# LayerNorm 1 writes the conditioned rows for the experts, and the residual rows are made aside

## The diff under test

The conditioning vectors are stored to DRAM and loaded back as rows. With g' = ln1_g (1 + sc2) and b' = ln1_b (1 + sc2) + sh2, made on VectorE within the last mixer, LayerNorm 1 writes h2 itself, to a buffer of its own. h2 is turned, routed and scattered, so that neither the router's tile nor the expert's rows need the vectors again. ALPHA times x1 is made in place in `tokens` by ScalarE (centre and scale) and GpSimd (times ALPHA ln1_g, plus ALPHA ln1_b). The diagonals, their products and the copies of their results are dropped. Each expert's turned rows are converted straight out of PSUM, in one ScalarE operation and one VectorE subtraction.

```diff
@@ sync, the loads within the last mixer
+                    if not step and j == 4:
+                        sp.wait_ge(ada2_r, 3)
+                        sp.dma_start(ada_rows[0:3].rearrange("c (k p) -> p c k", p=P), ada_c[:, 2:5, :], allow_slow_non_contiguous=True).then_inc(ada_out, 16)
+                    if not step and j == 6:
+                        sp.wait_ge(ada_out, 16)
+                        for dst, src in ((sh2_row, ada_rows[1]), (sc2_row, ada_rows[2]),
+                                         (bc[:, 4], a["ln1_g"][0]), (bc[:, 5], a["ln1_b"][0])):
+                            sp.dma_start(dst, src.partition_broadcast(P)).then_inc(cond_in, 16)
...
             sp.dma_start(w_o[:, 1], w_out[:, :, 512:1024]).then_inc(out_in[1], 16)
+            sp.dma_start(bc[:, 0], ada_rows[0].partition_broadcast(P)).then_inc(g1_in, 16)
+            sp.wait_ge(ada2_r, MIXERS)
+            sp.dma_start(ada_rows[3].rearrange("(k p) -> p k", p=P), ada_c[:, 5, :], allow_slow_non_contiguous=True).then_inc(late_out, 16)
             sp.wait_ge(pj_full, PJ_END)
-            for row, (name, off) in enumerate((("ln1_g", 0), ("ln1_b", 0), ("ln2_g", 0), ("ln2_b", 0))):
+            for row, name in enumerate(("ln1_g", "ln1_b")):
...
-            sp.wait_ge(rows_full, 4)
+            sp.wait_ge(late_out, 16)
+            sp.dma_start(bc[:, 1], ada_rows[3].partition_broadcast(P)).then_inc(g2_in, 16)
             gate_load(0, 0)
...
             up_load(1, 1)
+            sp.wait_ge(x1_r, ST)
+            for row, name in enumerate(("ln2_g", "ln2_b")):
+                sp.dma_start(bc[:, 4 + row], a[name][0].partition_broadcast(P)).then_inc(ln2_in, 16)
             down_load(1, 1)
@@ tensor
-            def rows_of(g):
-                pe.wait_ge(diag_r, KC * g + KC)
-                for j in range(2):
-                    if g:
-                        pe.wait_ge(grow_r, j + 1)
-                    for c in range(4):
-                        mm = pe.matmul(o_ps[j][:, c * P:c * P + P], ones[:], diag[:, 4 * j + c, :], start=True, stop=True)
-                    mm.then_inc(rows_full, 1)
...
-                else:
-                    rows_of(0)
                 out_proj(t, 1)
...
-                else:
-                    rows_of(1)
@@ scalar
+            act.wait_ge(post_in, 16 * 6)
+            for row in (2, 3):
+                act.activation(bc[:, row, :], bc[:, row, :], ACT.Copy, scale=ALPHA).then_inc(alpha_rows, 1)
+            def unit(t):
+                act.wait_ge(shift_r, t + 1)
+                act.activation(tokens[:, t, :], tokens[:, t, :], ACT.Identity, bias=shift[:, t:t + 1],
+                               scale=rstd[:, t:t + 1]).then_inc(unit_r, 1)
             for t in range(ST):
-                for k in range(KC if t < ST - 1 else KC // 2):
-                    if k % 4 == 0:
-                        act.wait_ge(h2t_full, 2 * t + k // 4 + 1)
-                    act.activation(hT[:, k, t * P:t * P + P], tr_ps[k // 4][:, (k % 4) * P:(k % 4) * P + P], ACT.Identity,
-                                   bias=ada_c[:, 3, k:k + 1], scale=ada_c[:, 4, k:k + 1]).then_inc(h2_ready, 1)
+                for j in range(2 if t < ST - 1 else 1):
+                    act.wait_ge(h2t_full, 2 * t + j + 1)
+                    act.activation(hT[:, 4 * j:4 * j + 4, t * P:t * P + P], tr_ps[j][:].rearrange("p (k n) -> p k n", k=4),
+                                   ACT.Copy).then_inc(h2_ready, 1)
+                if t < ST - 1:
+                    unit(t)
                 act.wait_ge(route_full, t + 1)
...
             def h_sel(slot, e):
                 act.wait_ge(selt_full, e + 1)
-                for k in range(KC):
-                    act.activation(hselT[:, k, :], banks[k // 4][:, (k % 4) * P:(k % 4) * P + P], ACT.Identity,
-                                   bias=ada_c[:, 3, k:k + 1], scale=ada_c[:, 4, k:k + 1]).then_inc(hsel_r, 1)
-                act.wait_ge(hsel_r, KC * e + KC)
-                act.activation(hs_hi[slot][:], hselT, ACT.Copy).then_inc(hs_hi_r, 1)
+                act.activation(hs_hi[slot][:].rearrange("p k n -> p (k n)"), pj_both[:].rearrange("p a n -> p (a n)"),
+                               ACT.Copy).then_inc(hs_hi_r, 1)
@@ vector, in the last mixer, step q == 5
+                        dve.wait_ge(cond_in, 64)
+                        for row in (4, 5):
+                            dve.scalar_tensor_tensor(out=bc[:, row, :], in0=sc2_row, scalar=1.0, in1=bc[:, row, :],
+                                                     op0=ALU.add, op1=ALU.mult).then_inc(cond_r, 1)
+                        dve.wait_ge(cond_r, 2)
+                        dve.tensor_tensor(bc[:, 5, :], bc[:, 5, :], sh2_row, ALU.add).then_inc(cond_r, 1)
@@ vector, layer_norm
+                if not turn:
+                    dve.scalar_tensor_tensor(out=h2_rows[:, t, :], in0=tokens[:, t, :], scalar=mv[:, t, 0:1],
+                                             in1=bc[:, 4, :], op0=ALU.subtract, op1=ALU.mult).then_inc(norm_r, 1)
+                    dve.wait_ge(rstd_r, t + 1)
+                    dve.wait_ge(norm_r, t + 1)
+                    dve.scalar_tensor_tensor(out=h2_rows[:, t, :], in0=h2_rows[:, t, :], scalar=rstd[:, t:t + 1],
+                                             in1=bc[:, 5, :], op0=ALU.mult, op1=ALU.add).then_inc(x1_r, 1)
+                    dve.scalar_tensor_tensor(out=shift[:, t:t + 1], in0=mv[:, t, 0:1], scalar=-1.0, in1=rstd[:, t:t + 1],
+                                             op0=ALU.mult, op1=ALU.mult).then_inc(shift_r, 1)
+                    return
@@ vector, behind place(0)
-            for k in range(KC // 2, KC):
-                dve.tensor_scalar(hT[:, k, (ST - 1) * P:S], tr_ps[1][:, (k % 4) * P:(k % 4) * P + P],
-                                  ada_c[:, 4, k:k + 1], ada_c[:, 3, k:k + 1], ALU.mult, ALU.add).then_inc(h2_ready, 1)
+            dve.tensor_copy(hT[:, 4:8, (ST - 1) * P:S], tr_ps[1][:].rearrange("p (k n) -> p k n", k=4)).then_inc(h2_ready, 1)
@@ gpsimd
+            def to_x1(t):
+                if t == 0:
+                    pool.wait_ge(alpha_rows, 2)
+                pool.wait_ge(unit_r, t + 1)
+                pool.tensor_tensor(tokens[:, t, :], tokens[:, t, :], bc[:, 2, :], ALU.mult).then_inc(x1g_r, 1)
+                pool.wait_ge(x1g_r, t + 1)
+                pool.tensor_tensor(tokens[:, t, :], tokens[:, t, :], bc[:, 3, :], ALU.add).then_inc(alpha_r, 1)
             for t in range(ST):
                 root(t, 0)
+                if t:
+                    to_x1(t - 1)
...
             for t in range(ST):
                 scatter(t)
+            to_x1(ST - 1)
...
-                for t in range(ST):
-                    pool.tensor_scalar(tokens[:, t, :], tokens[:, t, :], ALPHA, None, ALU.mult).then_inc(alpha_r, 1)
```

More of the change, by code:

```diff
@@ L87, in build @@
     x_slots = nc.dram_tensor("x_slots", [E * CAP, D], F32, kind="Internal").ap()
+    ada_rows = nc.dram_tensor("ada_rows", [4, D], F32, kind="Internal").ap()
     y_slots = nc.dram_tensor("y_slots", [E * CAP, D], F32, kind="Internal").ap()
@@ L113, in build @@
         work = part(50, 2)
-        diag = part(52, 4).rearrange("p (k n) -> p k n", k=KC)
         ada_acc = part(88, 4)
@@ L154, in build @@
         qiT = bcf[:, 4096:6144].rearrange("p (c n) -> p c n", c=4)
+        kiT_at = -(-nc.sbuf_base // 32) * 32
         kiT = sb("kiT", [P, S])
@@ L168, in build @@
         sel_silu = room[:, 3072:3584]
-        hselT = bcf[:, 2048:3072].rearrange("p (k n) -> p k n", k=KC)
+        h2_rows = nc.alloc_sbuf_tensor_at("h2_rows", [P, ST, D], F32, offset=kiT_at)
+        sc2_row, sh2_row = room[:, 0:1024], room[:, 2048:3072]
         sel_hid = bcf[:, 3072:3584]
@@ L199, in build @@
         rstd = sb("rstd", [P, ST])
+        shift = sb("shift", [P, ST])
         minus_half = sb("minus_half", [P, 1])
@@ L217, in build @@
         one = {n: sb("o_" + n, [P, ST]) for n in ("a", "b")}
-        banks = [ctx.enter_context(nc.psum_tensor(f"bank{i}", [P, 512], F32)) for i in range(2)]
+        pj_both = ctx.enter_context(nc.psum_tensor("pj_both", [P, 2, 512], F32))
+        banks = [pj_both[:, 0], pj_both[:, 1]]
         sc_both = ctx.enter_context(nc.psum_tensor("sc_both", [P, 2, 512], F32))
@@ L251, in build @@
         cols_r = sem("cols_r")
[L252 to L255, removed]
         ada1_s = sem("ada1_s")
@@ L289, in build @@
         ln_step = sem("ln_step")
+        ada_out = sem("ada_out")
+        late_out = sem("late_out")
+        cond_in = sem("cond_in")
+        cond_r = sem("cond_r")
+        g1_in = sem("g1_in")
+        g2_in = sem("g2_in")
+        ln2_in = sem("ln2_in")
+        shift_r = sem("shift_r")
+        alpha_rows = sem("alpha_rows")
+        unit_r = sem("unit_r")
+        x1g_r = sem("x1g_r")
         var_r = sem("var_r")
@@ L313, in build @@
         selt_full = sem("selt_full")
-        hsel_r = sem("hsel_r")
         sel_silu_r = sem("sel_silu_r")
@@ L467, in _ @@
```

(67 more changed lines are left out.)

## What the kernel has to compute

```python
ada = (c @ w_ada[l] + b_ada[l])[:, None, :]
sh1, sc1, g1, sh2, sc2, g2 = jnp.split(ada, N_ADA, axis=-1)
...
y = mixed @ w_out[l]
x = _layer_norm(DN_ALPHA * x + g1 * y, ln1_g[l], ln1_b[l])      # x1

h2 = x * (1.0 + sc2) + sh2                                      # the conditioned rows
y2 = _grouped_moe(h2, w_router, b_router, w_exp_gate[l], w_exp_up[l], w_exp_down[l])
x = _layer_norm(DN_ALPHA * x + g2 * y2, ln2_g[l], ln2_b[l])
```

## Baseline

| | |
|---|---|
| median of 3 runs | 983.55 us (983.11 to 988.09) |
| profiled execution, its own time | 983.94 us |
| its span | 981.7 us |
| mean granted TensorE clock | 0.971 |
| busy: PE / DVE / ACT / POOL | 92% / 57% / 45% / 32% |

### Its profile

The page is one execution under the profiler, slowest core; times in us unless marked ns, Lnnn a source line. Parts: engine busy times, 40 slices in busy tenths (PEclk is TensorE's granted clock), DMA queues, the critical chain, the costliest instruction groups (busy, mean ns, idle before and its releaser), DMA issues.

```text
span 981.7 us, 11987 instructions
## 1 busy us (share of the span) xinstructions
PE 901.9 (92%) x4295; PEld 667.4 (68%) x4295; DVE 556.4 (57%) x948; ACT 436.9 (45%) x710; POOL 310.5 (32%) x182
## 2 busy tenths in 40 slices
PE   4699999999999999999999997899999999999950
PEld 4477677887778777887775557767766776776620
DVE  4537636493447536463344556457757676765527
ACT  1153544425452445335460121475666567566311
POOL 0325253363548452855633103600000000000066
PEclk9899999999999999999999999899999999999985
DMA  9926255365643454337554609479999999999352
GB/s 295 334 97 199 87 188 187 95 174 165 214 147 110 157 198 164 116 91 246 173 193 178 257 1 336 159 272 371 381 387 384 377 391 381 385 382 351 124 183 99
DMA packets 134065, 221.53 MB, mean 226 GB/s; under 512 B 8736, under 2 KB 70516, under 8 KB 133768
## 3 DMA queue, kind: packets, MB, share of 16 engines
q1 hardware_dynamic: 126968, 195.83, 58.1%
q10 hardware_dynamic: 4752, 16.78, 4.3%
q0 software_dynamic: 2304, 8.39, 2.3%
HBM read 206.01 MB, written 23.15 MB: 233 GB/s over the span
## 4 chain that ended last, share of the span: by engine, by line
PE 63%; DVE 12%; issue 10%; POOL 8%; ACT 3%; SPq 3%; DMA 1%; DVEq 0%; POOLq 0%; ACTq 0%
PE bank L901 11%; PE sc_both L875 6%; PE sc_both L873 6%; PE sc_both L874 6%; PE bank L768 6%; PE bank L620 4%; PE bank L622 4%; PE bank L621 4%; DVE arena L1232 2%; POOL arena L1606 2%; DVE best L1230 2%; POOL wlo L1583 2%; PE bank L712 2%; PE bank L741 1%; PE bank L742 1%
## 5 line engine op out<-in xcount | busy, mean ns | idle before, releaser
L1583 POOL TENSOR_TENSOR wlo<-arena,whi 128x1024 fp32r<-128x1024 f32 x64 | 153.6, 2404 | 231.6 <-ACT whi L958 216.8
L620 PE MATMUL bank<-h_hi,whi 128*128 128x512 f32 x448 | 180.0, 402 | 3.1 <-POOL wlo L1583 2.0
L622 PE MATMUL bank<-h_hi,wlo 128*128 128x512 f32 x448 | 174.9, 390 | 0.0
L621 PE MATMUL bank<-h_lo,whi 128*128 128x512 f32 x448 | 174.7, 390 | 0.0
L901 PE MATMUL bank<-arena,bc 128*128 128x512 f32 x256 | 114.3, 600 | 0.8 <-DVE bc L1495 0.8
L1675 POOL DMA_INDIRECT arena<-y_slots,slot_i x8 | 7.7, 957 | 303.4 <-DMA y_slots<-soft 301.5
L620 PEld LDWEIGHTS bank<-h_hi,whi 128*128 128x128 f32 x448 | 84.2, 188 | 24.6 <-issue 6.5
L875 PE MATMUL sc_both<-w_lo,hs_hi 128*128 128x512 f32 x256 | 100.1, 391 | 0.0
L622 PEld LDWEIGHTS bank<-h_hi,wlo 128*128 128x128 f32 x448 | 84.1, 188 | 18.1
L621 PEld LDWEIGHTS bank<-h_lo,whi 128*128 128x128 f32 x448 | 84.3, 188 | 15.8
L1059 ACT ACTIVATE w_hi_u<-arena 128x1024 fp32r<-128x1024 f32 x64 | 62.5, 1048 | 70.9 <-PE sc_both L875 64.0
(11 more groups left out here) (207 smaller groups left out, 1581.7 us busy)
## 6 DMA issues: line engine op xcount, KB each, us to landing
arena<-in_w_exp_gate SPq DMA_DIRECT2D x16, 2048.0 KB, 10.4
arena<-in_w_exp_up SPq DMA_DIRECT2D x16, 2048.0 KB, 10.1
arena<-in_w_exp_down SPq DMA_DIRECT2D x16, 2048.0 KB, 9.9
arena<-in_w_ada SPq DMA_DIRECT2D x48, 512.0 KB, 5.1
arena<-in_w_merge_gate SPq DMA_DIRECT2D x32, 512.0 KB, 3.8
arena<-in_w_in SPq DMA_DIRECT2D x28, 512.0 KB, 4.4
arena<-row_bias SPq DMA_DIRECT2D x16, 640.0 KB, 5.7
x_slots<-in_x SPq DMA_DIRECT2D x16, 512.0 KB, 5.1
```

The costliest lines, as they stand in the source:

```text
L620: pe.matmul(ps[:], whi[:, slot, k, :], h_hi[:, k, :], start=(k == 0), stop=False)
L621: pe.matmul(ps[:], whi[:, slot, k, :], h_lo[:, k, :], start=False, stop=False)
L622: mm = pe.matmul(ps[:], wlo[:, slot, k, :], h_hi[:, k, :], start=False, stop=(k == KC - 1))
L1583: pool.tensor_tensor(wlo[:, slot], raw[:, slot], whi[:, slot].bitcast(F32), ALU.subtract).then_inc(lo_r, 1)
```

## Measured

The kernel needs nearly the same time, 0.3% more.

The changed kernel takes 987.52 us (median of 20 runs) where the kernel before takes 984.79 us beside it: a ratio of 1.003, interval 1.0021 to 1.004. It is slower by some 3 us, where 9.9 us less were forecast.

A forecast was written before the change was run, and what follows sets the result against it. TensorE was taken to set the end where the change acts, and to be the chain without a gap from the third expert; 3.6 + 0.5 + 5.8 = 9.9 us off 983.55 gave 973.8 us, range 970.5 to 979.5.

The forecast's parts named there:

- GpSimd's two passes over tile 2 must end before tile 3's root; it just fits.: LayerNorm behind the last projection: passes of some 2.9 us each; ScalarE can hand the tile over about 8 us before the root.
- the 128x1 step, put at 0.15 us: LayerNorm behind the last projection: a new VectorE step on 128x1 numbers costs some 0.15 us.
- The store is hidden by the four-slot ring.: Last mixer: 3,072 pieces of 4 bytes in the queue, counted as hidden by the ring and TensorE's gate products.
- The prediction's own way to slower: Last mixer: 4-byte pieces hold up weight chunks, TensorE starves some 15 us, kernel takes 989 us; slower had chance 0.04.
- The 2 MB of row loads and VectorE's three passes: Last mixer: row loads and three VectorE passes of about 1.3 us, counted as hidden by ring and gate products.
- The diagonal products go, 3.6 us.: Output projection on TensorE: products with diagonals between its halves, 1.78 us twice, go and nothing takes their place; 3.6 us.
- One copy for four, 0.5 us net.: Behind the last projection: four copies, 1.38 us, become one, 0.68 us; less a new 0.15 us step, net 0.5 us.
- The eight small operations go twice from the experts' start, 5.8 us.: Experts' start: eight small ScalarE operations stand on the chain twice, 2.90 and 2.91 us; 5.8 us go.

## Review

### Why the prediction was wrong

The main cause: GpSimd's passes that make x1 aside shut VectorE out of its LayerNorm steps, and cost 6.4 us. With the passes over tiles 0 to 2 left out, the ratio to the kernel before falls from 1.003 to 0.9965 (981.52 us). A second cost stands beside it: the conditioning vectors' store in 4-byte pieces costs 4.2 us. With the vectors stored in rows of 512 bytes instead, the ratio is 0.9987 (983.53 us). With both taken away it is 0.993, 977.11 us. So some 7 of the 9.9 us forecast were there, and 10 us of new cost lay over them; the other 3 us are mainly the experts' start, 1.8 us short, and a lower clock in tile 3's router product, 1.2 us. The 6.4 and the 4.2 us are differences of ratios whose intervals leave each uncertain by about 1.5 us.

- **"GpSimd's two passes over tile 2 must end before tile 3's root; it just fits."** This is the step that failed, and twice. The order was misread: in the program the passes over tile t-1 stand behind the root of tile t, so they start when VectorE starts the last LayerNorm step of tile t. And only the time of GpSimd was counted, at 2.9 us a pass; what it does to VectorE was put at nothing. The time does fit: with the passes put ahead of the root they take 2.35 us each and end 5.6 us before tile 3's root. VectorE's time is what was missed. The measured LayerNorm step is 1.28 us on tile 0, where GpSimd is idle, and 3.36 us on the other three; the 128x1 step, put at 0.15 us, took 0.15 us once and 2.3 us three times. That is 4.2 us for each of tiles 1 to 3. Tile 1's is hidden behind the projection. Tile 2's pushes the router's choice, and with it tile 3's residual, out past the end of the projection; tile 3's stands on the chain in full. From the projection's end to tile 3's router it took 16.2 us (592.60 to 608.83), against 10.1 us before.
- **What the lock is.** VectorE's step on tile 1 began 0.06 us behind GpSimd's pass and ended 1.09 us after it, and with the passes left out it took 1.28 us on all four tiles, with the new buffer and ScalarE's pass on the same tile still there. The Trainium skill, "SBUF — State Buffer", section "SBUF: two separate sides", says that VectorE and GpSimd share one pair of ports as an exclusive lock, taken for a whole instruction, also by a VectorE operation with two SBUF inputs against a GpSimd operation that reads SBUF. The traces agree: with the passes put ahead of the root, a step of the router's choice on 32 numbers for each partition took 2.11 us behind GpSimd's pass and 0.19 us in the changed kernel without one beside it, and it has two SBUF inputs; the reduction ahead of it has one, began 0.06 us behind the same pass and kept its 0.19 us.
- **A term that was not counted: the clock.** Tile 3's router product took 3.61 us instead of 1.97 us, 1.6 us more, at a granted clock of 0.50 (1.2 GHz). TensorE had stood idle for 4.33 us and, after eight turns, for 3.94 us. The kernel before falls to 0.50 here too, from about 603.4 to 606.8 us, but behind the router product, where only padding matmuls stand; its mean from 600 to 620 us is 0.76 and that of the change 0.74. That the late VectorE brings the fall forward is not shown: with the passes left out the product took 1.97 us, but with the store in rows as well it took 3.18 us, and both kernels have the same waits of TensorE there, 1.74 us.
- **"The store is hidden by the four-slot ring."** This term was put at nothing and cost 4.2 us. The prediction's own way to slower, that the 4-byte pieces hold up the weight chunks behind them and the kernel takes 989 us, had the mechanism right, and its size, 15 us, was too large. That the kernel came out near 989 us is chance: GpSimd's passes made up more of it. The DMA engines' share was 0.84 from 420 to 440 us at 79 GB/s (before: 0.34 at 96), a chunk took 15.6 us to land, and the last mixer ended 3.9 us later; TensorE was busy for 3.4 us less from 400 to 460 us. In the two other profiles with this store, those with the passes left out and with the passes ahead of the root, it was 2.6 and 2.0 us less (the latter with a granted clock of 0.91 from 440 to 460 us). The Trainium skill, "DMA: Bandwidth & Descriptors", section "Rules for kernel authors", says that a strided last dimension becomes one descriptor for each element. The trace agrees: packets under 512 bytes rose from 8,736 to 12,960, by 4,224, where the two stores have 4,096 elements, and with the larger store of 3,072 elements made in rows there are 9,884, 3,076 fewer. The 2 MB of row loads and VectorE's three passes were hidden, as forecast: with the store in rows they are still there, and the last mixer ends at 523.09 us, before the change at 523.46.
- **"The diagonal products go, 3.6 us."** Right. They are gone and nothing waits in their place: three halves stand in one piece. In the profile of the change this piece took 22.54 us, not 20.84 us, because the granted clock was at its lower level (0.50 from 530 to 532 us, 1.2 GHz) after a wait of 2.17 us. The kernel before has the same wait and kept 1.00. This 1.7 us is part of what the three kernels with the 4-byte store have in common, as told below.
- **"One copy for four, 0.5 us net."** Right in size. With the passes left out, from the projection's end (591.34 us) to tile 3's router (600.63 us) it took 9.3 us. Before, measured between the same points of the chain (590.59 and 600.49 us), it took 9.9 us.
- **"The eight small operations go twice from the experts' start, 5.8 us."** ScalarE's eight small operations on each expert's turned rows are gone from the chain, but the size did not hold. From the turn of the first expert's rows to the first down product it took 23.6 us instead of 27.6 us, 4.0 us less. TensorE has a row of padding matmuls there (products of ones that nobody reads), 4.02 us. Before, it waited 1.31 us more after them; now it waits for nothing after them, so they bound the first saving. From the first turn to the second it was 1.6 us (11.95 to 10.39) of the 2.9, and from the second turn to the down product 2.5 us (15.65 to 13.16) of the 2.9, as TensorE stands on the chain without a gap there too.

One slip of the sum: 983.55 less 9.9 is 973.65, not 973.8; it changes nothing.

The ledger by the profiles: 3.9 (mixer) - 3.6 (products) + 1.7 and 1.6 (clock) + 6.2 (lock, less the shorter copy) - 4.0 (experts' start) = 5.8 us, against 3.9 us by which the profiled span grew. Of the difference, 2.5 us are given back between tile 3's router and the first expert's turn (26.3 us before, 23.8 us after), where the wait at the branch to the experts became shorter, 3.34 us instead of 5.73 us. In the profiles of both kernels without the passes the stretch takes 26.4 and 26.3 us again; what makes it shorter was not tried. Behind the first down product 0.4 us are lost again.

### What to carry to other kernels

Before a pass is handed to GpSimd as free, look at what VectorE does in the same microseconds. Where it had operations with two SBUF inputs there, the two engines queued, and even a step on 32 numbers (0.19 us) waited out a pass of 2.35 us. Moving the passes to another place brought back 4.8 us where leaving them out brought 6.4 us, as small steps stood there too; that kernel, 982.74 us, is complete and 1.9 us below the kernel before. A store of columns as a row was 3,072 pieces of 4 bytes here; turn the columns first, and put the wait for the turned copy where it is needed, since a wait placed a few instructions early cost 2.3 us of its own. And when an operation is taken off the chain, look at what padding or other fixed work of the waiting engine lies beside it: here 4.02 us of padding matmuls left 1.6 us of a saving of 2.9 us.

### What the hardware showed that was not expected

- A VectorE step of 0.15 us was stretched to 2.31 us, fifteenfold, by one GpSimd instruction that touched none of its data. GpSimd's second pass was stretched in turn, from the 2.35 us that it takes where VectorE leaves it alone to 3.23 us.
- TensorE's clock fell at the start of the projection in the profiles of all three kernels that stored the vectors in 4-byte pieces (three halves in 22.5 us), and in none of the five others, the kernel before among them (20.84 us, there in separate pieces), though all have the same 2.17 us wait there. What ties the two together was not found, and it may be looser than it looks: in the kernel with the store in rows and TensorE's early wait the clock fell a little earlier, to 0.91 on average from 500 to 520 us, and with the passes ahead of the root it was 0.91 from 440 to 460 us as well, where the kernel before has 1.00 in both stretches.
